# Rotary rotation by a permutation matmul instead of a lane shuffle, with modulation and norm broadcasts as plain matmuls

**Profiler page.** The page is one execution under the profiler, slowest core; times in us unless marked ns, Lnnn a source line. Parts: engine busy times, 40 slices in busy tenths (PEclk is TensorE's granted clock), DMA queues, the critical chain, the costliest instruction groups (busy, mean ns, idle before and its releaser), DMA issues.

```text
span 1935.1 us, 30478 instructions
## 1 busy us (share of the span) xinstructions
PE 1846.1 (95%) x12330; PEld 1550.5 (80%) x12330; DVE 1084.0 (56%) x2138; ACT 871.4 (45%) x1518; POOL 331.4 (17%) x158
## 2 busy tenths in 40 slices
PE   6999999999999999998999999988999999899998
PEld 2765576786888888775788999987888999788897
DVE  4335655535111111246877656788755787875576
ACT  3314444524221222243565544546555554655553
POOL 0230222342444443330000000020001001000100
PEclk9999999899999999998999999999999999999999
DMA  9343411225322322354136655554333465443342
GB/s 347 137 157 114 153 56 58 74 97 220 108 93 93 100 96 94 129 212 174 67 99 230 209 196 194 177 172 139 134 120 123 150 192 169 137 137 120 122 151 77
DMA packets 76731, 272.26 MB, mean 141 GB/s; under 512 B 8240, under 2 KB 11568, under 8 KB 76592
## 3 DMA queue, kind: packets, MB, share of 16 engines
q1 hardware_dynamic: 74656, 266.37, 40.5%
q10 hardware_dynamic: 1936, 3.94, 0.6%
HBM read 269.23 MB, written 1.05 MB: 140 GB/s over the span
## 4 chain that ended last, share of the span: by engine, by line
PE 75%; DVE 12%; ACT 7%; issue 3%; POOL 1%; DMA 1%; ACTq 0%; SPq 0%; DVEq 0%
PE bank L984 22%; PE bank L985 20%; PE bank L986 20%; DVE low L1778 4%; ACT high L1378 2%; PE bank L1068 2%; PE bank L1133 2%; PE bank L1164 2%; PE bank L1146 2%; POOL few L1721 1%; DMA raw<-stream 1%; DVE tmp L2250 1%; PE bank L1259 1%; DVE hx L2122 1%; PE bank L1097 0%
## 5 line engine op out<-in xcount | busy, mean ns | idle before, releaser
L984 PE MATMUL bank<-h,high 128*128 128x256 f32 (+1 forms) x2208 | 713.6, 323 | 15.5 <-DVE h L1974 3.4
L985 PE MATMUL bank<-h,high 128*128 128x256 f32 (+1 forms) x2208 | 689.3, 312 | 0.0
L986 PE MATMUL bank<-h,low 128*128 128x256 f32 (+1 forms) x2208 | 688.8, 312 | 0.0
L1378 ACT ACTIVATE high<-raw 128x1024 fp32r<-128x1024 f32 x408 | 427.3, 1053 | 229.3 <-PE bank L986 224.4
L984 PEld LDWEIGHTS bank<-h,high 128*128 128x128 f32 x2208 | 418.8, 190 | 94.1 <-issue 53.1
L1778 DVE TENSOR_TENSOR low<-raw,high 128x1024 fp32r<-128x1024 f32 x287 | 357.1, 1250 | 158.7 <-ACT high L1378 157.8
L986 PEld LDWEIGHTS bank<-h,low 128*128 128x128 f32 x2208 | 418.3, 189 | 26.1
L985 PEld LDWEIGHTS bank<-h,high 128*128 128x128 f32 x2208 | 418.5, 190 | 23.3
L1712 POOL TENSOR_TENSOR low<-raw,high 128x1024 fp32r<-128x1024 f32 x121 | 292.4, 2422 | 548.6 <-ACT high L1378 548.6
L1721 POOL TENSOR_TENSOR few<-few,halves 128x2 f32<-128x2 f32 (+2 forms) x27 | 26.9, 998 | 703.3 <-DVE few L1884 703.3
L1822 DVE TENSOR_TENSOR gt<-bank,gt 128x512 f32<-128x512 f32 (+1 forms) x44 | 24.5, 557 | 189.9 <-PE bank L986 187.5
(11 more groups left out here) (304 smaller groups left out, 2742.5 us busy)
## 6 DMA issues: line engine op xcount, KB each, us to landing
raw<-stream SPq DMA_DIRECT2D x504, 512.0 KB, 3.4
xc<-x_in SPq DMA_DIRECT2D x1, 1024.0 KB, 5.8
xc<-ctx_in SPq DMA_DIRECT2D x1, 1024.0 KB, 8.0
cst<-consts ACTq DMA_DIRECT2D x1, 896.0 KB, 6.0
cst<-consts ACTq DMA_DIRECT2D x1, 704.0 KB, 4.1
ukw<-uk ACTq DMA_DIRECT2D x1, 512.0 KB, 5.1
uvw<-uv ACTq DMA_DIRECT2D x1, 512.0 KB, 7.1
out<-xc ACTq DMA_DIRECT2D x1, 512.0 KB, 2.9
```

The costliest lines, as they stand in the source:

```text
L984: mm(dst, wh, xh, start=start, stop=False)
L985: mm(dst, wh, xl, start=False, stop=False)
L986: return mm(dst, wl, xh, start=False, stop=stop)
L1378: do(high[:, i % PAIRS, :], raw[:, slot % SLOTS, :], ACTF.Copy).then_inc(S["hi"], 1)
```

**Timings so far.**

| what | value |
|---|---|
| time, median of 3 runs | 1938.57 us (1936.59 to 1942.19) |
| the profiled execution: its time, its span | 1936.59 us, 1935.1 us |
| granted TensorE clock, mean | 0.988 |
| TensorE matmul busy | 1846.1 us (95%) |
| weight load busy | 1550.5 us (80%) |
| VectorE busy | 1084.0 us (56%) |
| ScalarE busy | 871.4 us (45%) |
| GpSimd busy | 331.4 us (17%) |
| chain that ended last | PE 75%, DVE 12%, ACT 7%, issue 3% |

**Computes.**

```python
def rms_norm(x, g):
    xf = x.astype(jnp.float32)
    y = xf * lax.rsqrt(jnp.mean(xf * xf, axis=-1, keepdims=True) + NORM_EPS)
    return (y * g.astype(jnp.float32)).astype(x.dtype)
...
def apply_rope(x, cos, sin):
    """x (B, S, H, HEAD_DIM); rotate-half within each axis half of the head dims."""
    xr = x.astype(jnp.float32).reshape(x.shape[:-1] + (2, 2, HEAD_DIM // 4))
    x1, x2 = xr[..., 0, :], xr[..., 1, :]
    cs, sn = cos[:, None], sin[:, None]
    out = jnp.stack([x1 * cs - x2 * sn, x2 * cs + x1 * sn], axis=-2)
    return out.reshape(x.shape).astype(x.dtype)
...
        mod = silu_c @ w_ada[l] + b_ada[l]
        mod_c = silu_cc @ w_ada[l] + b_ada[l]
        sh1, sc1, gt1, sh2, sc2, gt2 = jnp.split(mod[:, None, :], 6, axis=-1)
        h = modulate(rms_norm(x, norm1_g[l]), sh1, sc1)
        qa, ka, va, qb, kb, vb, ga, gb = split_in_proj(h @ w_in[l])
        ya = window_attention_latent(apply_rope(qa, cos, sin), apply_rope(ka, cos, sin), va, kac, vac, sink_a[l])
        yb = full_attention_latent(apply_rope(qb, cos, sin), apply_rope(kb, cos, sin), vb, kbc, vbc)
```

**Patch.** Three places are rewritten. The rotation becomes a plain float32 matmul with a constant signed permutation (`rot64`, `rot16`) into a "trp" bank, on all tokens of the tile (512 for K, and for Q of layer 0), followed by three operations of VectorE: times sin, times cos in place, and the sum. TensorE waits for the tile to be drained or scaled, and the next use of the bank waits for the product with sin. The modulation's four transposes become four matmuls with two moving columns (`pick`, which sums the bands), and the reduction on VectorE goes. The broadcast of a norm with one group uses a matmul with the identity in place of a transpose. The constants are the same in size and place, and so is the order of the steps.

```diff
@@ -49,9 +49,6 @@
 CONST = dict(rot64=128, cos1=512, sin1=512, window=256)
 CONST2 = dict(ident=128, upper=128, center=128, rot16=128, cos2=256, sin2=256, causal=128,
               strictT=384, causalT=384)
-
-SWAP64 = [i ^ 16 for i in range(32)]
-SWAP16 = [i ^ 8 if i < 16 else i for i in range(32)]
 
 VEC = dict(c=16, b_ada=96, g1=16, g2=16, gf=8, qg=2, kg=2, sink=16, nw=16, kvw=2, conv=64,
            ibias=2, fbias=2, mlw=8, fw=8, pick=2)
@@ -726,7 +723,7 @@
             bank[s] = turn("lgt")
         elif kind in ("stick", "stay"):
             bank[s] = (turn("lgt"), turn("lgt"))
-        elif kind in ("adac", "totok", "absorb", "turn2", "gcol"):
+        elif kind in ("adac", "rope", "totok", "absorb", "turn2", "gcol"):
             bank[s] = turn("trp")
         elif kind == "weigh":
             bank[s] = (turn("trp"), turn("lgt"))
@@ -759,7 +756,7 @@
 fixed silu_zero silu col nsink
 ada adacopy adac mod gs
 sq sqsum mean var pow root bcast scaled norm_hi normlo hscale
-signs rope_cos rope_sin rope
+rope_pe rope_sin rope
 S masked_max sink_max sunk exp sunk_exp even turn turned_act turned_dve PV delivered_act delivered_dve
 hm_hi hm sig mixed mix_hi mix hid_hi hid
 totok totoked score relu scored conv select
@@ -798,7 +795,7 @@
         mean_64 = sb("mean_64", [P, 2])
         few = [sb(f"few{i}", [P, 16]) for i in range(2)]
         small = sb("small", [P, 64])
-        gfw, col, gcol, sign = (small[:, 32 + 8 * i:40 + 8 * i] for i in range(4))
+        gfw, col, gcol = (small[:, 32 + 8 * i:40 + 8 * i] for i in range(3))
         stats = [small[:, 8 + 6 * i:14 + 6 * i] for i in range(4)]
         small_sink = sb("small_sink", [P, 16])
         mod = sb("mod", [P, N_LAYERS * 48, 2])
@@ -905,10 +902,9 @@
         def rope_of(name, l, j):
 
             if name == "X":
-                x = X[l][:, j, :] if j < 6 else DQS[l][:, j - 6, :]
-                return x, SWAP16, sign[:, 1:2], const("cos2"), const("sin2")
-            x = (K if name == "K" else Q)[l][:, j, 0:SEQ]
-            return x, SWAP64, sign[:, 0:1], const("cos1", 0, SEQ), const("sin1", 0, SEQ)
+                return (X[l][:, j, :] if j < 6 else DQS[l][:, j - 6, :]), SEQ, const("rot16"), const("cos2"), const("sin2")
+            n = tokens(name, l)
+            return (K if name == "K" else Q)[l][:, j, :], n, const("rot64"), const("cos1", 0, n), const("sin1", 0, n)
 
         def normed(m):
 
@@ -1076,9 +1072,9 @@
                     if b in freed:
                         pe.wait_ge(*freed[b])
                     pe.wait_ge("adacopy", no["adacopy", key[0]])
-                    pe.wait_ge("in_ident", 16)
                     for j in range(4):
-                        ins = nc.tensor.transpose(banks[b][:, j * P:(j + 1) * P], ada_part[:, j * P:(j + 1) * P], ident)
+                        ins = mm(banks[b][:, 2 * j:2 * j + 2], ada_part[:, j * P:(j + 1) * P], vector("pick", 0, 2),
+                                 start=True, stop=True)
                     ins.then_inc(S["adac"], 1)
                     freed[b] = ("mod", no["modadd", key[0]])
 
@@ -1105,9 +1101,6 @@
                     pe.wait_ge("in_ident", 16)
                     pe.wait_ge("root", no["mean", m])
                     for t in range(n // P):
-                        if g == 1:
-                            ins = nc.tensor.transpose(banks[b][:, t * P:(t + 1) * P], r[:, t:t + 1].to_broadcast([P, P]), ident)
-                            continue
                         for i in range(g):
                             ins = mm(banks[b][i * P // g:(i + 1) * P // g, t * P:(t + 1) * P],
                                      r[:, t * g + i:t * g + i + 1].to_broadcast([P, P // g]), ident, start=True, stop=True)
@@ -1121,6 +1114,24 @@
                     else:
                         j = dict(hk=1, hc=0).get(m[0])
                         freed[b] = ("hscale", no["hscale", m[0], m[1], int(m[0][2:]) if j is None else j])
+
+                elif kind == "rope":
+                    name, l, j = key
+                    x, n, rot, _, _ = rope_of(*key)
+                    b = bank_of[step]
+                    pe.wait_ge(*(("in_cst2", 16) if name == "X" else ("in_cst", 16)))
+                    if b in freed:
+                        pe.wait_ge(*freed[b])
+                    if name == "K" and j == 1:
+                        pe.wait_ge("hscale", no["hscale", "hk", l, 1])
+                    elif name == "Q" and j >= 4:
+                        pe.wait_ge("hscale", no["hscale", f"hq{j}", l, j])
+                    elif name == "X" and j >= 6:
+                        pe.wait_ge(*drained["DQ", l, j - 6])
+                    else:
+                        pe.wait_ge(*drained[name, l, j])
+                    mm(banks[b][:, 0:n], rot, x, start=True, stop=True).then_inc(S["rope_pe"], 1)
+                    freed[b] = ("rope_sin", no[step])
 
                 elif kind == "S":
                     l, i, b_, t, j = key
@@ -1849,11 +1860,7 @@
                 elif kind == "modadd":
                     at = 4 * key[0]
                     dve.wait_ge("adac", no[step])
-                    groups = banks[bank_of["adac", key[0]]].rearrange("p (k g r) -> p k r g", g=4, r=32)[:, :, 0:2, :]
-                    own += 1
-                    nc.vector.tensor_reduce(mod[:, at:at + 4, :], groups, AX.X, ALU.add).then_inc(S["dve_own"], 1)
-                    dve.wait_ge("dve_own", own)
-                    tt(mod[:, at:at + 4, :], mod[:, at:at + 4, :],
+                    tt(mod[:, at:at + 4, :], banks[bank_of["adac", key[0]]][:, 0:8].rearrange("p (k s) -> p k s", s=2),
                        vector("b_ada", at, 4).unsqueeze(2).to_broadcast([P, 4, 2]), ALU.add).then_inc(S["mod"], 1)
 
                 elif kind == "gs":
@@ -1985,32 +1992,18 @@
                         op0=ALU.mult, op1=ALU.mult).then_inc(S["hscale"], 1)
 
                 elif kind == "rope":
-                    name, l, j = key
-                    x, swap, signs, cos, sin = rope_of(*key)
-                    dve.wait_ge(*(("in_cst2", 16) if name == "X" else ("in_cst", 16)))
-                    if key in (("K", 0, 0), ("X", 0, 1)):
-                        rot = const("rot16" if name == "X" else "rot64")
-                        nc.vector.tensor_reduce(signs, rot, AX.X, ALU.add).then_inc(S["signs"], 1)
-                        dve.wait_ge("signs", 2 if name == "X" else 1)
-                    swapped, kept = (tmp[no[step] % 2][:, i * SEQ:(i + 1) * SEQ] for i in range(2))
-                    if name == "K" and j == 1:
-                        dve.wait_ge("hscale", no["hscale", "hk", l, 1])
-                    elif name == "Q" and j >= 4:
-                        dve.wait_ge("hscale", no["hscale", f"hq{j}", l, j])
-                    elif name == "X" and j >= 6:
-                        dve.wait_ge(*drained["DQ", l, j - 6])
-                    else:
-                        dve.wait_ge(*drained[name, l, j])
+                    x, n, _, cos, sin = rope_of(*key)
+                    dve.wait_ge(*(("in_cst2", 16) if key[0] == "X" else ("in_cst", 16)))
+                    t = tmp[no[step] % 2][:, 0:n]
+                    dve.wait_ge("rope_pe", no[step])
                     if no[step] > 2:
                         dve.wait_ge("rope", no[step] - 2)
+                    tt(t, banks[bank_of[step]][:, 0:n], sin, ALU.mult).then_inc(S["rope_sin"], 1)
                     own += 1
-                    nc.vector.stream_shuffle(swapped, x, swap).then_inc(S["dve_own"], 1)
-                    tt(kept, x, cos, ALU.mult).then_inc(S["rope_cos"], 1)
+                    tt(x, x, cos, ALU.mult).then_inc(S["dve_own"], 1)
+                    dve.wait_ge("rope_sin", no[step])
                     dve.wait_ge("dve_own", own)
-                    stt(out=swapped, in0=swapped, scalar=signs, in1=sin, op0=ALU.mult, op1=ALU.mult).then_inc(S["rope_sin"], 1)
-                    dve.wait_ge("rope_cos", no[step])
-                    dve.wait_ge("rope_sin", no[step])
-                    tt(x, kept, swapped, ALU.subtract).then_inc(S["rope"], 1)
+                    tt(x, x, t, ALU.add).then_inc(S["rope"], 1)
 
                 elif kind == "S":
                     l, i, b_, t, j = key
```

**Estimate beforehand.** TensorE was taken to set the pace, 95% busy where the change acts. Rotations +11, narrow matmuls and broadcasts -3, dropped reduction -1, lighter VectorE -1.5, waits +2 gave +7.5 us: 1946 us, range 1938 to 1956.

**Effect.** Change in run time: +1.6%.

The change made the kernel slower: 1972.18 us median (1971.76 to 1973.71) against 1937.58 us, ratio 1.0165 with a 95% interval of 1.014 to 1.0188. The traced execution is shorter than the median, 1963.7 us (span 1962.2); of 15 executions ten took 1971.0 to 1974.1 us and five 1961.9 to 1967.3. The ratio takes in all 15, the median four of them. So two questions stand: where the 27.1 us come from by which this trace is longer than that of before, and the 8.5 us by which the median is longer than this trace.

The account below looks back on a forecast made before the run.

Parts of the forecast that it names:

- The direction: Whole kernel: TensorE is busy 95% of the span, so added matmuls are paid nearly in full; 0.65 slower, 0.08 faster.
- The price of a rotation matmul: 36 rotations on TensorE: about 0.5 us for each 512-column matmul, 0.22 us for 256 columns, together about +11 us.
- the other two edits are nearly free: Modulation and one-group broadcast on TensorE: narrow matmuls save perhaps 2 us over 24 chunks, broadcasts up to 1 us.
- the dropped reduction: VectorE's modulation reduction: its removal shortens a handful of exposed modulation waits by about 0.2 us, together 1 us.
- The waits: TensorE waits in order for hscale and for a turn bank freed by VectorE two rotations before: +2 us.
- VectorE's durations: A rotation's three remaining VectorE operations: some 1.1 us for 256 columns, about 2 us for 512.
- the reason for its gain: Second block's rotations: lighter VectorE returns 1 to 2 us of the 4.1 us TensorE lost to low halves.

**Why the prediction was wrong.**

**The main cause.** A plain float32 matmul runs on TensorE as two instructions, each with its own weight load, while a transpose of float32 runs as one; the change replaced 138 transposes by 138 such matmuls and added 36. The trace after has 192, 84 and 72 records for the 96 narrow matmuls, 42 broadcasts and 36 rotations, and about 39 us more work on TensorE, of which 13 us went into gaps it had anyway: 26 of the 27.1 us by which the traced executions differ. For the modulation a run shows it: with its matmuls in one instruction each it cost 6.8 us in place of 13.5. For the rotation the price of the pair is read from the trace; a rotation in one instruction was not run. In most executions the 1539 projection matmuls behind the last modulation chunk also seem to stand 117.8 ns apart and not 113.4, about 7 us, as one traced pair shows (181.3 against 174.5 us for them); for the change itself this is inferred from its times, as its traced execution had 113.4. Forecast were 1946 us and at most 1956; the median was 1972.18 us against 1937.58, ratio 1.0165 (1.014 to 1.0188).

**The direction** was right: TensorE sets the pace (95% busy before, 96% after), and work was added to it.

**The price of a rotation matmul was about half of what it is.** The forecast took 0.52 us for 512 columns and 0.22 for 256 from records of the scores and the latent attention, dividing by the number of records. Each pair of records is one matmul, so either price is that of half a matmul; the one for 512 columns was also read where the granted clock was 0.50, and the same scores took half as long after, at 1.00. Nor is a score's matmul, of 64 rows, a rotation's of 128: at 1.00 it takes 0.53 us. Among the projections a rotation of 512 columns cost 0.86 us and one of 256 0.43, the former against 0.23 us for a projection matmul (fp32r, one record): 3.8 times as much. The Trainium skill, "FP8 and Floating Point Precision", section "TensorE Precision Notes", has true FP32 as four passes through the array; the 3.8 agree with it. So 36 rotations are 20.6 us of TensorE at the full clock, not 11, and 23 in the trace of these matmuls alone. Put where the rotations stand, with nobody reading them, they raised the time by only 10.2 us, because TensorE had gaps at these places: 9.7 us of its idle time went. That the 11 us of the forecast come near the 10.2 is luck: the price was about half of the real one, and the gaps were not counted.

**The step "the other two edits are nearly free" failed, in sign.** It expected 2 us back from the narrow matmuls, 1 us from the broadcasts and 1 us from the dropped reduction. It set eight records of the norm's mean (0.95 us) against four transposes (0.50 us) as if they were eight matmuls; they were four. A chunk takes 0.91 us now. The modulation alone cost 13.5 us (1952.42 against 1938.95), the broadcast alone 3.4 us (1942.30). With the modulation's matmuls in one instruction (fp32r), 6.8 us of the 13.5 were left: so the second instruction makes half of it, and the rest goes with the slower spacing, which took 6.8 us in that kernel's trace too. Nothing of the gain expected from the dropped reduction is seen.

**The waits were not shown to be larger than forecast.** The forecast put 2 us on waits for the scaling and the banks. The rotation alone cost 15.5 us, its matmuls alone 10.2, but two of the four executions of the former ran at a lower granted clock (0.983 and 0.985, 1957 to 1959 us); the other two (0.990 and 0.993) took 1951 us, some 2 us above the matmuls alone at a like clock. One wait is plain: from the scaling of the last Q tile to the first score's mask of layer 0 it took 5.75 us in place of 3.85. Waits do not explain the outcome: modulation and broadcast cost 13.5 and 3.4 us without any rotation.

**VectorE's durations were right, the reason for its gain was not.** Three operations take 1.2 us for 256 columns (forecast 1.1) and 2.0 us for 512 (forecast 2), and the 4.1 us that TensorE lost to low halves in the second block were gone. But they were gone too with only the 36 matmuls added, VectorE as heavy as before. The likely reading is that TensorE, with more to do, came later to these halves, so that added matmuls took the place of the wait.

**The spacing of the projections was not in the forecast at all.** With only the last of 24 modulation chunks made narrow in the kernel before, seven of ten executions took 1944.4 to 1947.1 us, against a median of 1939.72 before; with only that chunk put back in the change, the median fell from 1972.18 to 1965.68 us, though one of four executions took 1973.1. Traces show what the group does to the stretch behind it, not why.

**The parts** by themselves, 13.5 + 3.4 + 15.5 = 32.4 us, make up nearly all of the 34.6 us by which the medians differ; their ratios add up to 1.81%, against 1.65% for the whole.

**What to carry to other kernels.**

Set the count of records in a group against the count of matmuls in the code before a row is used as a price: here twice as many records as matmuls meant that the type runs as two instructions, and the price was that of the pair. Look up the granted clock of the row as well. Replacing a float32 transpose by a plain float32 matmul is then no even trade, even when the moving side has only two columns: a record of two columns took 0.11 us from start to start (0.91 / 8), a transpose of 128 columns 0.125 (0.50 / 4), and the matmul has two of them. That the weight load sets the time of either is the likely reading, not a tested one. To tell a matmul's own cost from the waits it brings, put it where it stands with nobody reading it, and compare executions at a like clock: here 10.2 of 15.5 us by the medians, where the 5.3 between the two shrink to about 2 at a like clock.

**What the runs showed of the hardware.**

The same 256-column fp32r matmuls, at full granted clock and without a wait, ran 113.4 or 117.8 ns apart and kept the spacing over 1539 matmuls, until something else came into the stream: 174.5 or 181.3 us, 6.8 us apart. A group of two-column matmuls in between turned either into the other (five of five traces), whether of one or two instructions each; four transposes left 113.4 ns behind them (five of five). The group came without its reduction on VectorE each time, and no run parts the two. The Trainium skill, "TensorE: Matmul & The Clock Gate", section "Back-to-back issue gap", puts the isolated gap at N/2.4 + 2.5 ns; an estimate by it for 256 columns is 109 ns. Both spacings here, each matmul with its own weight load, are above it.
